# Loading w2 in 2 MB transfers with 16 KB pieces, in the loop of a mixture-of-experts trunk layer

## The chip, the cores and the metric

The kernel runs on one core of one Trainium2 chip. The metric is the device time of one execution in microseconds (us), and lower is better. Three runs gave 1734.09 to 1735.19 us with a median of 1734.9 us. One execution was also profiled; the rows and stretches below come from it.

## What is computed

One layer of a trunk: 256 tokens of 2048 channels in float32. Two attention branches and a gated merge come first, then a router picks two of 16 experts per token, and every expert's weights are read in full:

```python
xt = x.reshape(T, D)                                   # T = 256, D = 2048
combine = grouped_top2_combine(xt, w_router, b_router)
moe = jnp.zeros_like(xt)
for e in range(N_EXPERTS):                             # 16
    he = jax.nn.silu(xt @ w1[i, e]) * (xt @ w3[i, e])  # 2048 -> 1024
    moe = moe + combine[:, e:e + 1] * (he @ w2[i, e])  # 1024 -> 2048
ple = jax.nn.sigmoid(x @ w_ple_gate[i]) * (p[i] @ w_ple[i])
x = layer_norm(ALPHA * x + moe.reshape(B, S, D) + ple, ln2_g[i], ln2_b[i])
```

Each of w1, w3 and w2 is 8 MB per expert, so a pair of experts brings 48 MB.

## The kernel before

Up to about 835 us the kernel computes the projections, both attentions, the merge, the first normalisation, the router and, among the gate of the per-layer embedding, the first pair of experts. From there a loop (`with pe.Fori(0, n_more)`, and one for each engine) runs over the pairs 1 to 7. All engines are programmed by hand with semaphores; no planner orders anything.

For a pair, `pair_steps` on TensorE (line 1026) does: 16 rounds `up` (line 970), eight with w1 and eight with w3, each with one chunk of 1 MB from either expert, 64 token slots an expert, the experts side by side in the two halves of the array; with the first eight rounds it spreads the pair before into the sum (`spread`, line 1013). Then `turn_hidden` (line 997) waits for VectorE's product (line 1394) and transposes the hidden values in eight blocks of 128 columns. Then come eight steps `down` (line 985), each with one w2 chunk of 1 MB from either expert. After the first `down` stands `gather` (line 948), which collects the tokens of the next pair, and after the fourth `spread_matrix`. Each `up` and `down` adds 2 to `weights_used`.

The weights come through 12 slots of 1 MB (8 KB in each of 128 partitions): slots 0 to 5 are the tensor `ring`, 6 is the last third of `QKT`, 7 is `VB`, 8 and 9 lie in XH (shown as XH_too), 10 and 11 in XL (XL_too). In the loop the chunks of a pair take the slots in the order 6, 7, 0, 1, 8, 9, 10, 11, 2, 3, 4, 5, four times over. SyncE issues the 48 transfers of a pair in the order in which they are used (`pair_loads`, line 391): before each it waits until the chunk that held the slot 12 chunks earlier has been used (line 395), and it issues at line 396. `weights_in` has one semaphore per slot, and TensorE waits on it in `pair_arrived` (line 963). A chunk of w1 or w3 is 256 rows of 1024 columns, two neighbouring rows to a partition. A chunk of w2 is 128 rows of 2048 columns, one row to a partition; so every transfer is 128 pieces of 8 KB.

When the last pair is done, TensorE spreads it (line 1019), VectorE adds (line 1376) and takes statistics (line 1415), and the second normalisation writes the output (line 411).

Of the kernel before, what the change touches and what calls it, by code (L numbers as in the profile page):

```python
# [14 lines left out]
P = 128  # L15
SEQ, D, FF, PLE = 256, 2048, 1024, 256
CHUNK, HD, HA, KVA, HB = 64, 64, 16, 2, 16
# [8 lines left out]
TT = SEQ // P  # L26
KT = D // P
PANEL = 512
# [11 lines left out]
RING = 6  # L40
RING_LOOP = 12
# [13 lines left out]
W1C = 8  # L55
PAIR = 2 * 3 * W1C
UPS = 2 * W1C
K_LOOP = K_PG + PAIR + N_PG
# [23 lines left out]
SLOT_OF = slot_order()  # L82
# [6 lines left out]
def landing(k):  # L89

    return 16 * SLOT_OF[:k + 1].count(SLOT_OF[k])


def first_at(u):

    return 2 * u + max(0, u - PG_AHEAD)
# [36 lines left out]
def build(nc, x, p, w_in, w_pa, w_pb, w_o, attn_sinks, relb_table, ln1_g, ln1_b, w_router, b_router,  # L133
          w1, w3, w2, w_ple, w_ple_gate, ln2_g, ln2_b, t5_table, square, bucket, out):
    with ExitStack() as ctx:
        def sb(name, shape, dt=F32):
            return ctx.enter_context(nc.sbuf_tensor(name, shape, dt))

        def sem(name):
            return ctx.enter_context(nc.semaphore(name))  # L140
# [7 lines left out]
        ring = sb("ring", [P, RING, CW])  # L148
        X = sb("X", [P, TT, D])
        XH, XH32 = sb_pair("XH", [P, KT, SEQ], F32R, F32)  # L150
        XL, XL32 = sb_pair("XL", [P, KT, SEQ], F32R, F32)
        WH, WH32 = sb_pair("WH", [P, UBUF, UNIT], F32R, F32)
        WL, WL32 = sb_pair("WL", [P, UBUF, UNIT], F32R, F32)
        biasB = sb("biasB", [P, HB, SEQ])
        QKT = sb("QKT", [P, 24, SEQ])
        KA = sb("KA", [P, KVA, SEQ])
        VA = sb("VA", [P, TT, KVA * HD])
        VB = sb("VB", [P, TT, HB * HD])
        gates = sb("gates", [P, 2, KT, SEQ])
        S = sb("S", [P, 2, 2, SEQ])  # L160
        PT = sb("PT", [P, 2, 4, P])
        ident = sb("ident", [P, P])
# [39 lines left out]
        HS = gates[:, 1, 0:4, :].rearrange("q a b -> q (a b)")  # L202
# [17 lines left out]
        PS = ctx.enter_context(nc.psum_tensor("PS", [P, 8, 512], F32))  # L220
        B_LOGIT, B_PT, B_Y = 4, 6, 7
        B_H1, B_H3, B_Y4 = 0, 2, 4
# [2 lines left out]


        weights_in = [sem(f"weights_in{s}") for s in range(RING_LOOP)]
        weights_used = sem("weights_used")
        wh_ready, wl_ready = sem("wh_ready"), sem("wl_ready")
        units_used = sem("units_used")  # L230
# [59 lines left out]
        def wide(a):  # L290
            return a.rearrange("q a b -> q (a b)")
# [5 lines left out]
        def slot(k):  # L297
            return slot_at[SLOT_OF[k]]

        def slot_kn(k, n):  # L300
            return slot(k).rearrange("q (k n) -> q k n", n=n)


        @block.sync
        def _(sp):
# [30 lines left out]
            for h in range(2):  # L336
                c = slice(h * (D // 2), (h + 1) * (D // 2))
# [12 lines left out]
            k = K_Q  # L350
# [21 lines left out]
            def expert_chunk(pair, c):  # L372

                m, q, e = c // (2 * W1C), c // 2 % W1C, c % 2
                expert = bass.ds(pair * 2 + e, 1)
                if m < 2:
                    return (w1, w3)[m][0][expert, 2 * P * q:2 * P * (q + 1), :].rearrange("e (p k) n -> p e (k n)", k=2), D
                return w2[0][expert, P * q:P * (q + 1), :].rearrange("e (k p) n -> p (e k) n", p=P), D

            for n in range(PG_AHEAD):  # L380
                ple_gate_load(K_PG + n, n)
            k, n = K_MOE, PG_AHEAD
            for c in range(PAIR):
                load(k, *expert_chunk(0, c))
                k += 1
                if c % 2 == 1 and PG_AHEAD <= c // 2 < UPS:
                    ple_gate_load(k, n)
                    k, n = k + 1, n + 1
            assert k == K_LOOP and n == N_PG

            def pair_loads(pair, i):

                for c in range(PAIR):
                    src, width = expert_chunk(pair, c)
                    sp.wait_ge(weights_used, i * PAIR + (PAIR + c - RING_LOOP + 1))
                    sp.dma_start(slot_kn(K_LOOP + c, width), src).then_inc(weights_in[SLOT_OF[K_LOOP + c]], 16)  # L396

            with sp.Fori(0, NPAIR - 1) as i:
                pair_loads(i + 1, i)
# [300 lines left out]
        def _(pe):  # L700
# [57 lines left out]
            for n in range(4 * K_KVA, 4 * K_Q):  # L758
                pe.wait_ge(lo_ready, n + 1)
                unit(n)  # L760
                for h in range(2):
                    k = 2 * n + h
                    for v in range(2):
                        c = UNIT // 2 * h + P * v
# [194 lines left out]
            def pair_slot(it, first, later):  # L959

                return K_MOE + first if it is FIRST else K_LOOP + later

            def pair_arrived(it, first, later):
                k = pair_slot(it, first, later)
                if it is FIRST:
                    arrived(k)
                else:
                    pe.wait_ge(weights_in[SLOT_OF[k]], it(PAIR // RING_LOOP * 16, landing(k) - PAIR // RING_LOOP * 16))

            def up(it, m, c):  # L970

# [13 lines left out]
            def down(it, c):  # L985

                for e in range(2):
                    pair_arrived(it, first_at(UPS) + 2 * c + e, 2 * UPS + 2 * c + e)
                for j in range(NP_):
                    for e in range(2):  # L990
                        k = pair_slot(it, first_at(UPS) + 2 * c + e, 2 * UPS + 2 * c + e)
                        mm = pe.matmul(PS[SLOTS * e:SLOTS * e + SLOTS, B_Y4 + j, :], HT[:, c, SLOTS * e:SLOTS * e + SLOTS],  # L992
                                       slot(k)[:, PANEL * j:PANEL * j + PANEL],
                                       start=(c == 0), stop=(c == W1C - 1), skip_group_check=True)
                mm.then_inc(weights_used, 2)

            def turn_hidden(it):

                for f in range(2):
                    pe.wait_ge(h_ready, it(2, f + 1))  # L1000
                    for b in range(4):
                        mm = pe.transpose(PS[:, B_H1 + f, P * b:P * b + P], HS[:, PANEL * f + P * b:PANEL * f + P * b + P], ident[:, :])  # L1002
                    mm.then_inc(ht_ps, 1)

            def spread_matrix(it):
# [442 lines left out]
```

## Time and profile before

| | before |
|---|---|
| median of 3 runs | 1734.9 us |
| the profiled execution | 1734.88 us |
| its span, first to last instruction | 1732.7 us |
| mean granted TensorE clock | 0.988 of full |
| TensorE busy | 1581.3 us (91%) |
| VectorE busy | 566.7 us (33%) |
| ScalarE busy | 438.7 us (25%) |
| bytes moved | 540.54 MB in 123930 packets |

The page cuts the span into 40 slices of 43.3 us. Its chain follows the work that ended last back from the end, each piece to what released it. A line that names the DMA in it is the time from a transfer's issue to its landing, the time in the queue included. Matmuls are pipelined, so the starts of neighbouring groups say more than their ends.

### The profile page before, as it was taken

Reading aid. Unit: us, or ns where it says so; the run is one execution under the profiler, and the core shown is the slowest. Engines: PE = TensorE matmul, PEld = TensorE weight load, DVE = VectorE, ACT = ScalarE, POOL = GpSimd, SP = SyncE. Lnnn points to the kernel's source line nnn. Section 1 sums busy time; section 2 is a strip of 40 time slices with the busy share of each in tenths; the row PEclk is TensorE's granted clock in tenths of the full one; section 3 lists DMA queues with packets and bytes.
Section 4 is the critical chain, followed back from the end, with each engine's and each line's share of the span. In section 5 each row is a group of like instructions: output and inputs, shape, how many; then the busy total and the mean of one; then the engine's idle time right before and its main releaser. Section 6 shows DMA issues by size and latency. Waiting matters only on the chain.

```text
span 1732.7 us, 22481 instructions
## 1 busy us (share of the span) xinstructions
PE 1581.3 (91%) x8954; PEld 995.4 (57%) x8954; DVE 566.7 (33%) x982; ACT 438.7 (25%) x785; POOL 86.3 (5%) x83
## 2 busy tenths in 40 slices
PE   7999999999999997999997988988979979889885
PEld 7999899999899876565522424324324324243241
DVE  4555566655666666333210011001101100100015
ACT  4444455555555454233000000000000000000001
POOL 1100033222000000000000000000000000000001
PEclk9999999999999998999999999999999999999998
DMA  9755644544565541888999999999999999999993
GB/s 316 251 191 172 194 146 145 183 159 146 206 218 170 194 170 49 339 336 341 405 421 422 421 422 422 422 422 422 422 422 422 422 421 422 422 422 422 422 423 130
DMA packets 123930, 540.54 MB, mean 312 GB/s; under 512 B 11297, under 2 KB 14049, under 8 KB 73953
## 3 DMA queue, kind: packets, MB, share of 16 engines
q1 hardware_dynamic: 122288, 533.36, 78.6%
q0 software_dynamic: 1152, 4.24, 0.7%
q10 hardware_dynamic: 432, 2.16, 0.3%
q8 instruction: 38, 0.62, 0.1%
q14 instruction: 20, 0.16, 0.0%
HBM read 537.58 MB, written 2.15 MB: 311 GB/s over the span
## 4 chain that ended last, share of the span: by engine, by line
PE 65%; DMA 29%; DVE 4%; issue 1%; ACT 1%; SPq 1%; POOL 0%; DVEq 0%; ACTq 0%
DMA XL_too<-in_w 28%; PE PS L727 24%; PE PS L740 12%; PE PS L992 11%; PE PS L979 8%; PE PS L954 4%; PE PS L800 1%; PE PS L821 1%; PE PS L811 1%; PE PS L766 1%; PE PS L1002 1%; SPq L396 0%; PE PS L888 0%; PE PS L749 0%; DVE gates L1396 0%
## 5 line engine op out<-in xcount | busy, mean ns | idle before, releaser
L1083 DVE TENSOR_TENSOR WL<-ring,WH 128x512 fp32r<-128x512 f32 x416 | 290.1, 704 | 265.2 <-ACT WH L472 261.2
L472 ACT CAST WH<-ring 128x512 fp32r<-128x512 f32 x416 | 255.4, 619 | 309.2 <-PE PS L727 168.3
L727 PE MATMUL PS<-XH,WH 128*128 128x256 f32 x1152 | 330.6, 287 | 1.7 <-DVE S L1108 1.7
L727 PE MATMUL PS<-XL,WH 128*128 128x256 f32 x1152 | 327.2, 284 | 0.0
L727 PE MATMUL PS<-XH,WL 128*128 128x256 f32 x1152 | 327.0, 284 | 0.0
L979 PE MATMUL PS<-ring,gates 128*64 128x512 f32 x976 | 229.9, 597 | 34.1 <-DMA ring<-in_w 34.1
L727 PEld LDWEIGHTS PS<-XH,WH 128*128 128x128 f32 x1152 | 222.1, 193 | 7.3 <-issue 4.6
L727 PEld LDWEIGHTS PS<-XH,WL 128*128 128x128 f32 x1152 | 222.2, 193 | 0.0
L727 PEld LDWEIGHTS PS<-XL,WH 128*128 128x128 f32 x1152 | 222.2, 193 | 0.0
L979 PEld LDWEIGHTS PS<-ring,gates 128*64 128x64 f32 x976 | 76.0, 136 | 174.9 <-issue 174.8
L992 PE MATMUL PS<-ring,gates 128*64 128x512 f32 x640 | 146.4, 600 | 9.9 <-DVE gates L1396 8.4
L740 PE MATMUL PS<-WH,XH 128*128 128x512 f32 x320 | 127.1, 397 | 0.9 <-DVE WL L1083 0.9
L740 PE MATMUL PS<-WL,XH 128*128 128x512 f32 x320 | 125.4, 392 | 0.0
L740 PE MATMUL PS<-WH,XL 128*128 128x512 f32 x320 | 125.2, 391 | 0.0
L1376 DVE TENSOR_TENSOR biasB<-PS,biasB 128x512 f32<-128x512 f32 x64 | 44.1, 689 | 240.7 <-PE PS L1019 240.7
L979 PE MATMUL PS<-QKT,gates 128*64 128x512 f32 x200 | 90.5, 595 | 18.6 <-DMA VB<-in_w 18.6
L992 PEld LDWEIGHTS PS<-ring,gates 128*64 128x64 f32 x640 | 47.1, 138 | 95.3 <-issue 93.3
L1394 DVE TENSOR_TENSOR gates<-PS,gates 128x512 f32<-128x512 f32 x16 | 10.3, 686 | 269.1 <-PE PS L979 269.1
L979 PE MATMUL PS<-XL_too,gates 128*64 128x512 f32 x336 | 76.7, 597 | 20.1 <-DMA XL_too<-in_w 20.1
L979 PE MATMUL PS<-VB,gates 128*64 128x512 f32 x200 | 91.1, 598 | 0.0
L979 PE MATMUL PS<-XH_too,gates 128*64 128x512 f32 x336 | 76.7, 597 | 12.5 <-DMA XH_too<-in_w 12.5
L438 POOL TENSOR_SCALAR S<-S,rden 128x128 f32<-128x128 f32 (+1 forms) x64 | 62.8, 991 | 326.4 <-DVE rden L1151 326.4
(194 smaller groups left out, 1352.6 us busy)
## 6 DMA issues: line engine op xcount, KB each, us to landing
ring<-in_w SPq DMA_DIRECT2D x202, 1024.0 KB, 23.5
ring<-in_w_in SPq DMA_DIRECT2D x66, 1024.0 KB, 5.2
XH_too<-in_w SPq DMA_DIRECT2D x58, 1024.0 KB, 23.5
XL_too<-in_w SPq DMA_DIRECT2D x58, 1024.0 KB, 23.5
QKT<-in_w SPq DMA_DIRECT2D x33, 1024.0 KB, 23.4
VB<-in_w SPq DMA_DIRECT2D x33, 1024.0 KB, 25.3
ring<-in_w_o SPq DMA_DIRECT2D x12, 1024.0 KB, 5.0
ring<-in_w_ple_gate SPq DMA_DIRECT2D x12, 1024.0 KB, 5.0
```

The lines of the kernel that those rows point to most:

```text
L438: last = pool.tensor_scalar(S[:, s % 2, sub, 0:kt * P], S[:, s % 2, sub, 0:kt * P], rden[:, s % 2, sub:sub + 1], None, ALU.mult)
L472: act.copy(WH[:, n % UBUF, :], slot(k)[:, UNIT * q:UNIT * q + UNIT]).then_inc(wh_ready, 1)
L727: mm = pe.matmul(o[:, m, :], a, b, start=(first and q == 0 and m % 2 == 0 and i == 0), stop=(last and q == 3 and i == 2), skip_group_check ...
L740: mm = pe.matmul(ps[:, t, :], a, b, start=(first and q == 0 and i == 0), stop=(last and q == 3 and i == 2), skip_group_check=True)
L766: mm = pe.matmul(PS[:, 2 * P_KVA + v, 0:SEQ], a, b, start=(k == 0 and i == 0), stop=(k == KT - 1 and i == 2))
L800: mm = pe.matmul(PS[:, B_LOGIT + sub, 0:keys], QKT[h, 8 * br + i, P * t:P * t + P], rhs, start=True, stop=True)
L811: mm = pe.transpose(PS[:, B_PT, P * n:P * n + P], S[:, s % 2, sub, P * k:P * k + P], ident[:, :])
L954: mm = pe.matmul(o[:, k, :], X[:, t, 2 * P * (k // 2) + k % 2:2 * P * (k // 2 + 1):2], OH[:, t, :, :].rearrange("q e s -> q (e s)"), start ...
L979: mm = pe.matmul(PS[SLOTS * e:SLOTS * e + SLOTS, (B_H1, B_H3)[m] + f, :], XG[:, 2 * c + q, SLOTS * e:SLOTS * e + SLOTS], slot_kn(k, FF)[:, ...
L992: mm = pe.matmul(PS[SLOTS * e:SLOTS * e + SLOTS, B_Y4 + j, :], HT[:, c, SLOTS * e:SLOTS * e + SLOTS], slot(k)[:, PANEL * j:PANEL * j + PANEL],
L1083: dve.tensor_tensor(WL[:, n % UBUF, :], slot(k)[:, UNIT * q:UNIT * q + UNIT], WH[:, n % UBUF, :].bitcast(F32), ALU.subtract).then_inc(wl_r ...
L1376: dve.tensor_tensor(a, PS[:, B_Y4 + j, :], a, ALU.add).then_inc(acc_written, 1)
```

## The change

In the loop a transfer of w2 is 2 MB: 256 rows of one expert, two neighbouring rows to a partition, in one piece of 16 KB that fills two neighbouring slots (2 and 3, 4 and 5, 6 and 7, 0 and 1, 8 and 9, 10 and 11). For that the last third of QKT and VB become neighbours in one tensor QKV. The order of the w2 transfers is: rows 0 to 255 of expert 0, the same of expert 1, the next 256 rows of expert 0, and so on; so two w2 steps use four slots, and the first of the two waits for both transfers. Row 2p of a block lies in the first half of a partition's piece and row 2p + 1 in the second, so a w2 step now takes every second row of 256, and `turn_hidden` transposes every second column of the hidden values to match. The first pair, ahead of the loop, keeps transfers of 1 MB and takes the same rows in each. The w2 transfers have semaphores of their own (`two_in`). A transfer into slots that w2 held waits until all four of their group have been used.

```diff
@@ -152,10 +152,11 @@
-        QKT = sb("QKT", [P, 24, SEQ])
         KA = sb("KA", [P, KVA, SEQ])
         VA = sb("VA", [P, TT, KVA * HD])
-        VB = sb("VB", [P, TT, HB * HD])
+        QKV = sb("QKV", [P, 24 * SEQ + TT * HB * HD])
+        QKT = QKV[:, 0:24 * SEQ].rearrange("q (a b) -> q a b", b=SEQ)
+        VB = QKV[:, 24 * SEQ:].rearrange("q (t d) -> q t d", t=TT)
@@ -225,6 +226,7 @@
+        two_in = [sem(f"two_in{s}") for s in range(0, RING_LOOP, 2)]
@@ -300,6 +302,28 @@
+        def two_slots(k):
+
+            s = SLOT_OF[k]
+            assert s % 2 == 0 and SLOT_OF[k + 1] == s + 1
+            if s < RING:
+                return wide(ring[:, s:s + 2, :])
+            return {6: QKV[:, 16 * SEQ:], 8: wide(XH32[:, :, :]), 10: wide(XL32[:, :, :])}[s]
+
+        W2_AT = 2 * UPS
...
@@ -375,7 +399,15 @@
-                return w2[0][expert, P * q:P * (q + 1), :].rearrange("e (k p) n -> p (e k) n", p=P), D
+                v, half = q // 2, q % 2
+                src = w2[0][expert, 2 * P * v:2 * P * (v + 1), :].rearrange("e (p k) n -> p e (k n)", k=2)
+                return src[:, :, D * half:D * half + D], D
+
+            def two_of_w2(pair, g):
+
+                v, e = g // 2, g % 2
+                expert = bass.ds(pair * 2 + e, 1)
+                return w2[0][expert, 2 * P * v:2 * P * (v + 1), :].rearrange("e (p k) n -> p e (k n)", k=2)
@@ -390,10 +422,20 @@
             def pair_loads(pair, i):
 
-                for c in range(PAIR):
+                for c in range(W2_AT):
                     src, width = expert_chunk(pair, c)
-                    sp.wait_ge(weights_used, i * PAIR + (PAIR + c - RING_LOOP + 1))
+                    before = PAIR + c - RING_LOOP
+                    sp.wait_ge(weights_used, i * PAIR + (before + 1 if before >= PAIR else before // 4 * 4 + 4))
                     sp.dma_start(slot_kn(K_LOOP + c, width), src).then_inc(weights_in[SLOT_OF[K_LOOP + c]], 16)
+                for g in range(W1C):
+                    c = W2_AT + 2 * g
+                    before = PAIR + c - RING_LOOP
+                    if before % PAIR < W2_AT:
+                        sp.wait_ge(weights_used, i * PAIR + (before + 2))
+                    elif g % 2 == 0:
+                        sp.wait_ge(weights_used, i * PAIR + (before // 4 * 4 + 4))
+                    sp.dma_start(two_slots(K_LOOP + c).rearrange("q (e n) -> q e n", e=1),
+                                 two_of_w2(pair, g)).then_inc(two_in[SLOT_OF[K_LOOP + c] // 2], 16)
@@ -965,7 +1007,14 @@
-                    pe.wait_ge(weights_in[SLOT_OF[k]], it(PAIR // RING_LOOP * 16, landing(k) - PAIR // RING_LOOP * 16))
+                    c = k - K_LOOP
+                    each, count = one_landed(c) if c < W2_AT else two_landed(c)
+                    signal = weights_in[SLOT_OF[k]] if c < W2_AT else two_in[SLOT_OF[k - k % 2] // 2]
+                    pe.wait_ge(signal, it(each, count - each))
+
+            def w2_at(c, e):
+
+                return W2_AT + 4 * (c // 2) + 2 * e + c % 2
@@ -985,10 +1034,10 @@
             def down(it, c):
 
                 for e in range(2):
-                    pair_arrived(it, first_at(UPS) + 2 * c + e, 2 * UPS + 2 * c + e)
+                    pair_arrived(it, first_at(UPS) + 2 * c + e, w2_at(c, e))
                 for j in range(NP_):
                     for e in range(2):
-                        k = pair_slot(it, first_at(UPS) + 2 * c + e, 2 * UPS + 2 * c + e)
+                        k = pair_slot(it, first_at(UPS) + 2 * c + e, w2_at(c, e))
@@ -999,7 +1048,7 @@
-                        mm = pe.transpose(PS[:, B_H1 + f, P * b:P * b + P], HS[:, PANEL * f + P * b:PANEL * f + P * b + P], ident[:, :])
+                        mm = pe.transpose(PS[:, B_H1 + f, P * b:P * b + P], HS[:, PANEL * f + 2 * P * (b // 2) + b % 2:PANEL * f + 2 * P * (b // 2 + 1):2], ident[:, :])
```

## Rows read from the trace of the kernel before

**Rows 1.** The page: memory traffic in 40 slices of the span, and the chain's lines.

```profile
GB/s 316 251 191 172 194 146 145 183 159 146 206 218 170 194 170 49 339 336 341 405 421 422 421 422 422 422 422 422 422 422 422 422 421 422 422 422 422 422 423 130
DMA XL_too<-in_w 28%; PE PS L727 24%; PE PS L740 12%; PE PS L992 11%; PE PS L979 8%; PE PS L954 4%; PE PS L800 1%; PE PS L821 1%; PE PS L811 1%; PE PS L766 1%; PE PS L1002 1%; SPq L396 0%; PE PS L888 0%; PE PS L749 0%; DVE gates L1396 0%
```

**Rows 2.** Busy times by stretch, one turn of the loop (first line: the columns).

```profile
core 0: us, PE busy (x) PEld busy (x) DVE busy (x) ACT busy (x) POOL busy (x), PEclk, DMA share, GB/s
1187.38:1306.65 119.27, 104.47 (x474) 40.48 (x475) 11.50 (x22) 5.35 (x7) 0.00 (x0) 1.00 1.01 422
```

**Rows 3.** DMA packets of one turn, 1068.13 to 1187.38.

```profile
DMA packets 6911, 50.33 MB, mean 422 GB/s; under 512 B 768, under 2 KB 768, under 8 KB 768
```

**Rows 4.** DMA packets of 20 to 30 us, and two stretches.

```profile
DMA packets 1956, 3.90 MB, mean 390 GB/s; under 512 B 58, under 2 KB 58, under 8 KB 1955
...
826.00:828.00 2.00, 2.00 (x12) 0.57 (x8) 0.21 (x1) 0.00 (x0) 0.00 (x0) 1.00 1.03 438
```

**Rows 5.** The chain around one pair's turn: start us, us, what.

```profile
1037.96 25.48 DMA XL_too<-in_w
...
1063.58 3.67 PE PS L979 x16
...
1070.46 3.65 PE PS L992 x16
1074.11 7.74 PE PS L954 x64
1081.85 10.45 PE PS L992 x48
...
1092.67 7.04 PE PS L992 x32
```

**Rows 6.** TensorE in order of time: w1 rounds after the first pair, last w2 step.

```profile
876.30 3.65 PE L979 MATMUL PS<-ring,gates 128*64 128x512 f32 x16
...
880.94 3.65 PE L979 MATMUL PS<-XH_too,gates 128*64 128x512 f32 x16
...
1103.34 3.65 PE L992 MATMUL PS<-ring,gates 128*64 128x512 f32 x16 [0.22 <-DMA ring<-in_w]
```

**Rows 7.** SyncE's issues in order of time, from 1070 and from 1075 us.

```profile
1074.14 12.16 SPq L396 DMA_DIRECT2D ring<-in_w  x4
...
1085.47 0.83 SPq L396 DMA_DIRECT2D ring<-in_w  x2
```

**Rows 8.** The chain from the last pair's last w3 chunks on.

```profile
1634.34 25.50 DMA XL_too<-in_w
...
1659.98 3.67 PE PS L979 x16
...
1666.86 5.21 PE PS L992 x16
...
...
1704.55 1.02 ACT gates L686
```

**Rows 9.** A SyncE issue after an empty queue; stretches with columns as in rows 2.

```profile
828.46 0.33 SPq L321 DMA_DIRECT2D VB<-in_w  x1
...
828.00:829.00 1.00, 1.00 (x5) 0.57 (x4) 0.54 (x1) 0.00 (x0) 0.00 (x0) 1.00 0.12 49
829.00:830.00 1.00, 1.00 (x6) 0.83 (x5) 0.75 (x2) 0.00 (x0) 0.00 (x0) 1.00 0.87 147
830.00:831.00 1.00, 1.00 (x6) 0.81 (x6) 0.00 (x0) 0.00 (x0) 0.00 (x0) 1.00 0.67 246
...
1666.86:1672.00 5.14, 5.14 (x17) 1.55 (x17) 1.19 (x6) 0.00 (x0) 0.00 (x0) 0.69 1.02 424
...
1698.00:1699.00 1.00, 1.00 (x8) 0.33 (x6) 0.00 (x0) 0.00 (x0) 0.00 (x0) 1.00 0.31 131
```

**Rows 10.** TensorE's weight loads in one turn, by form.

```profile
L954 PEld LDWEIGHTS PS<-gates,X 128*128 128x128 f32 x64 | 7.6, 196 | 0.8 <-issue 0.8
...
L1002 PEld LDWEIGHTS PS<-ident,gates 128*128 128x128 f32 x9 | 1.0, 140 | 3.7 <-DVE gates L1394 3.7
```

## What the change is predicted to do, and why

> **What bounds the kernel now.** I read the page first, then the stretches by pair, then the chain. The page's slices show memory traffic that changes from slice to slice until about 850 us and is then flat at 422 GB/s to the last slice, and its chain has a w1 or w3 transfer in it for 28% of the span [rows 1]. That flat part is the loop over pairs 1 to 7. One turn of it takes 119.27 us, TensorE is busy for 104.47 us of it, and the DMA share stands at 1.01 [rows 2]. So the loop is held by its transfers: 48 MB a turn, 119.27 / 48 = 2.485 us for each MB. VectorE and ScalarE have 11.5 and 5.4 us of work in a turn and don't matter. In the chain [rows 5] a transfer of 25.48 us ends, TensorE starts 0.14 us later, and the "25.48" is the time in a queue of about ten transfers, not the time of one.
>
> Inside a turn TensorE isn't always waiting. After the last w3 chunk it turns the hidden values, starts the first w2 step at 1070.46, gathers for the next pair for 7.74 us, and runs without a wait until about 1099.7 [rows 5]; it meets the DMA again at the last w2 step [rows 6]. The last pair is different in one way that matters: from 1659.98 on, the end is set by TensorE alone, through eight w2 steps to 1704.55, and then by the final sums and the normalisation, 28.1 us that the change doesn't touch [rows 8].
>
> **What the change removes: packets.** A turn moves 6911 packets, of which 768 are small ones: 16 engines x 48 transfers, one completion each [rows 3]. So an engine sends 8 data packets of 8 KB and one small one per MB. What a packet costs beside its bytes I take from two saturated rates: 390 GB/s while the projection weights come in 2 KB pieces, and 422 GB/s in the loop [rows 2, 4]. Per MB that is 2.689 us for 33 packets an engine against 2.485 us for 9: 0.204 us / 24 = 8.5 ns a packet. With 16 KB pieces, 2 MB take 9 packets an engine where they took 18, so a transfer pair saves 9 x 8.5 = 77 ns, and the 8 of a turn save 0.61 us, 0.038 us per MB of w2. The bounds: no saving at all if the pieces are cut again on the way, and at most the 438 GB/s that two full microseconds near 826 us show [rows 4], which is 2.394 us per MB, or 16 x 0.091 = 1.45 us a turn. Slower pieces of 16 KB I can't exclude outright, but the only two sizes in the trace get faster with size; I take 0.61. The Trainium skill ("DMA: Bandwidth & Descriptors", section "Why small descriptors are slow (HBM only)") puts the fixed part at about 3 cycles a packet; an estimate from its 850 MHz is 3.5 ns, under half of the 8.5 ns that the rates here give. By it a turn would save 0.25 us and the kernel would end near 1736.
>
> **What it adds: TensorE waits for four slots at once.** A w2 step needs rows from both experts. It needed 2 MB; now even steps wait for two transfers of 2 MB, and odd steps find theirs there. The first w2 step so starts when the fourth MB after the last w3 chunk has landed: 1063.44 + 4 x 2.447 = 1073.2, plus 0.14, is 1073.4 against 1070.46, 2.9 us later. On TensorE the gather, the other w2 steps and the next pair's first chunks are queued behind that wait. In a middle pair this costs nothing as long as the DMA queue stays filled, so I follow who waits to issue.
>
> The w2 transfers for the last four slots of a turn are issued by SyncE behind the first group, so after the second w2 step. Before, the first two of those went out at 1074.14, and the second two at 1085.47 [rows 7]. Now both wait until 1073.4 + 3.65 + 7.74 + 3.48 = 1088.3 [rows 5]. What is still queued then ends with MB 12 of w2, landing at 1063.44 + 12 x 2.447 = 1092.8; packets stop about 0.8 us before a landing (in the last pair the landing works out at 1659.85 + 16 x 2.485 = 1699.6, and the share is 0.31 in the microsecond to 1699) [rows 9]. So the transfers run dry at 1092.0 and new ones come at 1088.5. An issue at 828.46 brought data from about 829.1 [rows 9]. The lead is 3.5 us, needed is about 0.7: the queue stays filled, with 2.8 us to spare, where it had over 17.
>
> The later waits are looser. The next pair's w1 chunks 0 to 3 go out after step 3, near 1095.3, and the queue ends at 1102.6; 4 to 7 after step 5, near 1102.7, before 1112.5; 8 to 11 after step 7, near 1109.8, before 1122.5. Steps 6 and 7 start when all w2 has landed, 1102.7, and end at 1109.8; the first w1 chunks wait for TensorE by 2.2 us. TensorE makes that up: while its own pace decides, a w1 round with its spread takes 4.64 us [rows 6], against 4.97 us for 2 MB, 0.33 us gained in each of eight rounds. So a middle turn is 119.27 - 0.61 = 118.66 us. If the cover goes, a dry queue costs at least 1.5 us (below). SyncE issues 8 instructions instead of 16 for w2 and nothing is queued behind them but later loads.
>
> **Edits that cost nothing.** The turn's eight transposes now load every second column. A strided load takes 196 ns in the gather and the plain one 140 ns in the turn [rows 10], so 8 x 56 ns = 0.4 us at most. The 2.9 us wait for MB 4 covers it; if that cover went it would be 0.4 us in the last pair only. The new tensor is a renaming of the same columns. The first pair keeps its 1 MB transfers, with every second row in each; pieces of 8 KB stay pieces of 8 KB.
>
> **The last pair and the sum.** Six turns ahead of it save 6 x 0.61 = 3.7 us, so the last w3 chunk lands at 1659.85 - 3.66 = 1656.2. The w2 group of 4 MB lands 9.8 us later, at 1666.0; the first w2 step starts at 1666.1, against 1666.86 before. So 2.9 of the 3.7 us are given back here. From there to the end of step 7 TensorE needs what it needed: 1704.55 - 1666.86 = 37.7 us [rows 8], which gives 1703.8. Steps 6 and 7 need MB 16, landed at 1695.3, and start at 1696.8: no wait. The end comes 0.75 us earlier: span 1731.95, and with the 2.2 us between span and time (1734.88 and 1732.7, itself the median's 1734.9) 1734.1 us.
>
> The 37.7 us hold a first step of 5.21 us where others take 3.65: the granted clock was 0.69 of full over it (its 1.2 GHz level for part of it), after the short pauses around the turn [rows 8, 9]. The pause before this step grows now, so I keep that cost. Without it, the time is 1732.6. The Trainium skill ("TensorE: Matmul & The Clock Gate", section "HAM oscillation — how this bites in real kernels") says that a wait for a DMA between groups of matmuls lets the clock fall for the group behind it. By that rule all seven first w2 steps would lose about 1.6 us of TensorE time; the trace has one of seven.
>
> **Rivals.**
> 1. The queue runs dry (slower). Place: SyncE's two issues after the second w2 step. Should TensorE's slow clock reach into the gather, or the start of the 2 MB transfers need more lead, the 2.8 us are gone; from then each turn pays. Around 828 us an empty queue moved 49 + 147 + 246 = 442 KB in 3 us, so it lost 2 us, 1.5 us of it after the issue [rows 9]. 7 x 1.5 - 0.75 = +9.8, 1744.6 us; half of that, where only some engines run dry, 1739. For it: 14 us of lead are taken away. Against it: the one slow step cost only 1.56 us, and the clock is back for the gather.
> 2. The pieces are still cut to 8 KB: the change doesn't do what it says. Saved are 8 small packets a turn, 0.07 us; the group wait stays. The last w3 chunk lands at 1659.4, the first w2 step starts at 1669.5, the end is 1707.2: +2.6 us, 1737.5 us. For it: no packet over 8 KB is in the trace, so nothing shows that one exists.
> 3. Long pieces remove more than the count of packets says, up to the 438 GB/s: 6 x 1.45 = 8.7 us, MB 4 of w2 at 1660.7, end at 1698.5: -6.0 us, 1728.9 us. For it: short stretches at that rate exist, at an empty queue's restart. Against it: taking off all nine packets' 8.5 ns leaves 2.409 us per MB, 435 GB/s, which no count of packets can pass.
>
> **Chances.** Forecast 0.56, rival 1 0.2, rival 2 0.12, rival 3 0.12. A measurement of this kernel tells 0.2%, 3.5 us, from no change: faster is below 1731.4, slower above 1738.4. Rival 3 is faster, with a little of the forecast's edge: 0.14. Rival 1 is slower, most of it: 0.2. The rest, 0.66, is the same. The range takes in rival 2, half of rival 1's cost and a part of rival 3: 1730 to 1740.
>
> **What would show it.** In the trace of after: 5120 data packets a turn in place of 6144, and 640 small ones in place of 768; turns of 118.7 us at about 424 GB/s; the first w2 step 2.9 us later after the last w3 chunk's step than before; SyncE's issues for the last w2 group at one time after the second w2 step, and no slice under full DMA share behind them; the last first step at about 1666.1. I am wrong if packets per turn don't fall, if a turn gets longer than 119.3 us (a dry queue), or if the last pair's wait for MB 4 isn't there.

## The result: 0.5% slower, and the profile after

Beside before on the same chips, the changed kernel took 1744.4 us (median of 8 runs, 1740.4 to 1746.8) against 1734.99 us (8 runs, 1733.5 to 1739.7): a ratio of 1.0047, with a 95% interval of 1.0032 to 1.0063. The prediction was 1734.1 us in a range of 1730 to 1740, with the same as the likeliest class. It was wrong: the time lies outside the range and on the slower side.

The page after (memory traffic in 40 slices, the chain by engine and by line):

```profile
span 1739.2 us, 22257 instructions
GB/s 318 249 190 175 193 149 139 193 146 146 222 200 185 192 154 49 338 341 335 405 421 425 417 422 427 415 422 421 422 423 421 423 426 417 422 427 417 422 421 102
PE 74%; DMA 21%; DVE 3%; ACT 1%; issue 1%; SPq 0%; POOL 0%; DVEq 0%; ACTq 0%
```

The loop's traffic was flat at 422 in [rows 1]; now it sways between 415 and 427. The turns of the loop, in columns as in [rows 2], with their sum:

```profile
951.62:1070.97 119.35, 105.04 (x474) 39.63 (x475) 11.50 (x22) 5.35 (x7) 0.00 (x0) 0.99 1.01 421
...
1190.61:1309.31 118.70, 104.88 (x475) 39.20 (x475) 11.51 (x22) 5.35 (x7) 0.00 (x0) 0.99 1.01 422
...
1428.78:1548.42 119.64, 105.40 (x474) 39.78 (x474) 11.50 (x22) 5.35 (x7) 0.00 (x0) 0.99 1.01 422
...
sum 715.77, PE 630.90 PEld 237.07 DVE 69.04 ACT 32.10 POOL 0.00; mean PE 105.15 PEld 39.51 DVE 11.51 ACT 5.35 POOL 0.00
```

Six turns take 715.77 us, 119.30 each. Before, they took 1664.52 - 948.69 = 715.83 us by the starts of the transposes. So nothing is gained, though one turn of the six shows the predicted length. The packets did fall. This is the view of [rows 3] for the turn from 1070.97:

```profile
DMA packets 5763, 50.38 MB, mean 421 GB/s; under 512 B 640, under 2 KB 640, under 8 KB 640
```

5760 were forecast. And this is TensorE in order of time around the last pair's transposes, to be read beside [rows 8]:

```profile
1662.85 3.65 PE L1028 MATMUL PS<-XL_too,gates 128*64 128x512 f32 x16 [1.31 <-DMA XL_too<-in_w]
1667.39 1.34 PE L1051 MATMUL PS<-ident,gates 128*128 128x128 f32 x8 [0.89 <-DVE gates L1443]
1672.65 5.49 PE L1041 MATMUL PS<-ring,gates 128*64 128x512 f32 x16 [3.92 <-DMA ring<-in_w]
```

The first w2 step now waits 3.92 us for its four slots and then takes 5.49 us. In this profile the first step is slow in all seven turns of the loop, where before the change one was.

The profiled execution is 6.5 us longer than before's. Measured from the first pair's transposes: those start 2.6 us later (836.53 against 833.92), ahead of anything the change does in the loop; the first turn is 0.3 longer; the six turns give nothing; and from the last transposes to the end it is 71.81 us in place of 68.18, 3.6 more. The 2.6 us are chance: over the profiles of this case the first pair's transposes start anywhere from 832.4 to 838.8 us, and one of before with only its gather moved has 838.84. A second profile of the changed kernel has 833.76 there, and still a span of 1741.7 us, because its six turns sum to 720.87:

```profile
948.59:1069.66 121.07, 106.70 (x474) 39.95 (x475) 11.51 (x22) 5.35 (x7) 0.00 (x0) 0.97 1.00 417
...
1310.12:1428.78 118.66, 105.00 (x475) 39.20 (x475) 11.51 (x22) 5.35 (x7) 0.00 (x0) 0.99 1.00 419
```

So the turns' length is what varies, between 118.66 and 121.4 us. This second execution, 1743.9 us, stands nearer to the median than the first one, 1741.3: of the 9.0 us by which its span is over before's, 5.0 lie in the six turns and 4.1 behind the last transposes. The hole, a stretch in which the DMA engines run short of work, is plain in the first of these turns. SyncE's issue of the last two w2 transfers, and the traffic around it:

```profile
971.86 0.81 SPq L437 DMA_DIRECT2D ring<-in_w  x2
```

```profile
968.00:970.00 2.00, 2.00 (x12) 0.74 (x13) 1.23 (x1) 0.00 (x0) 0.00 (x0) 1.00 1.02 434
970.00:972.00 2.00, 2.00 (x12) 0.65 (x10) 0.00 (x0) 0.00 (x0) 0.00 (x0) 1.00 0.62 262
972.00:974.00 2.00, 2.00 (x12) 0.72 (x10) 0.00 (x0) 0.00 (x0) 0.00 (x0) 1.00 0.68 156
974.00:976.00 2.00, 2.00 (x12) 0.64 (x10) 0.00 (x0) 0.00 (x0) 0.00 (x0) 1.00 0.91 385
```

The engines start to run out near 970, 21.4 us behind the transposes, almost 2 us before the new transfers are issued at 971.86 (+23.3, counted from the start of the turn's transposes), and the rate is back only after 974.

### The profile page after: what moved, and what is told of

The parts are those of the page before. It is cut to its first block, busy times and chain, and to the rows that moved or that the text cites. A ratio compares the mean times of both kernels' runs of the same rounds, so it can differ in the third digit from the quotient of the medians.

```text
span 1739.2 us, 22257 instructions
## 1 busy us (share of the span) xinstructions
PE 1587.0 (91%) x8954; PEld 991.7 (57%) x8954; DVE 566.5 (33%) x982; ACT 438.7 (25%) x785; POOL 86.2 (5%) x83
## 4 chain that ended last, share of the span: by engine, by line
PE 74%; DMA 21%; DVE 3%; ACT 1%; issue 1%; SPq 0%; POOL 0%; DVEq 0%; ACTq 0%
PE PS L769 24%; DMA ring<-in_w 20%; PE PS L1041 14%; PE PS L1028 13%; PE PS L782 12%; PE PS L996 4%; PE PS L1068 2%; PE PS L842 1%; PE PS L863 1%; PE PS L853 1%; PE PS L808 1%; PE PS L930 0%; DMA X<-in_x 0%; DVE biasB L1425 0%; PE PS L791 0%
## 5 line engine op out<-in xcount | busy, mean ns | idle before, releaser
L1028 PE MATMUL PS<-ring,gates 128*64 128x512 f32 x976 | 229.9, 598 | 28.2 <-DMA ring<-in_w 28.2
L1041 PE MATMUL PS<-ring,gates 128*64 128x512 f32 x640 | 177.3, 632 | 28.3 <-DMA ring<-in_w 27.3
L1028 PEld LDWEIGHTS PS<-ring,gates 128*64 128x64 f32 x976 | 71.7, 136 | 171.9 <-issue 171.8
L1041 PEld LDWEIGHTS PS<-ring,gates 128*64 128x64 f32 x640 | 56.5, 146 | 103.5 <-issue 101.5
L1028 PE MATMUL PS<-QKV,gates 128*64 128x512 f32 x400 | 98.2, 596 | 9.3 <-DMA QKV<-in_w 9.2
L996 PEld LDWEIGHTS PS<-gates,X 128*128 128x128 f32 x576 | 71.1, 203 | 8.1 <-issue 6.5
```

Of the source, the lines that this page charges most:

```text
L996: mm = pe.matmul(o[:, k, :], X[:, t, 2 * P * (k // 2) + k % 2:2 * P * (k // 2 + 1):2], OH[:, t, :, :].rearrange("q e s -> q (e s)"), start ...
L1028: mm = pe.matmul(PS[SLOTS * e:SLOTS * e + SLOTS, (B_H1, B_H3)[m] + f, :], XG[:, 2 * c + q, SLOTS * e:SLOTS * e + SLOTS], slot_kn(k, FF)[:, ...
```

## The experiments

Two theories. **A:** long pieces do save 0.6 us a turn, and the saving is lost since the last two w2 transfers are issued too late, behind the four-slot wait and a first step at a slow clock, so DMA engines run dry. **B:** the long transfers or pieces themselves cost time between transfers, whenever they are issued. Times of issue are given from the start of the turn's transposes; turns are means of the six from the second pair's transposes on.

**The old transfers under the new waits.**

```diff
...
-                    sp.dma_start(two_slots(K_LOOP + c).rearrange("q (e n) -> q e n", e=1),
-                                 two_of_w2(pair, g)).then_inc(two_in[SLOT_OF[K_LOOP + c] // 2], 16)
+                    for half in range(2):
+                        sp.dma_start(slot_kn(K_LOOP + c + half, D),
+                                     two_of_w2(pair, g)[:, :, D * half:D * half + D]).then_inc(two_in[SLOT_OF[K_LOOP + c] // 2], 16)
```

> The changed kernel with each 2 MB transfer of w2 cut into two of 1 MB with 8 KB pieces; order, slots and all waits stay as in the change. Theory A (the packets do save 0.6 us a turn, but the last two w2 transfers of a turn are issued so late, behind the wait for four slots, that some DMA engines run dry for 0.7 us a turn): the w2 group lands 9.94 us after the last w3 chunk in place of 9.78, a turn takes about 119.9 us, and the kernel some 4 us more than the changed one. Theory B (nothing runs dry in a way that counts; long transfers or long pieces themselves cost time between transfers, which eats their saving): with the old transfers a turn takes 119.3 us again and the kernel is no slower than the changed one.

Measured: 1741.9 us against 1734.5, ratio 1.0038 (1.0026 to 1.005). The w2 group lets the first step start 5.41 us behind the transposes (5.25 in the changed kernel: 0.16 us more for 4 MB, as 0.038 us per MB asks), and a turn takes 119.82 us; the holes are there (156 GB/s from 1096 to 1098). Theory B's 119.3 is refuted: with the old transfers the turns are 0.5 us longer than before's, which all lie within 0.15 us of 119.3. Against the changed kernel they say nothing, since its two profiles have 119.30 and 120.15. That the kernel would be 4 us above the changed one didn't come: the ratios' intervals overlap.

**2 MB transfers of two 8 KB pieces.**

```diff
...
-                return w2[0][expert, 2 * P * v:2 * P * (v + 1), :].rearrange("e (p k) n -> p e (k n)", k=2)
+                return w2[0][expert, 2 * P * v:2 * P * (v + 1), :].rearrange("e (k p) n -> p (e k) n", p=P)
...
-                    sp.dma_start(two_slots(K_LOOP + c).rearrange("q (e n) -> q e n", e=1),
+                    sp.dma_start(two_slots(K_LOOP + c).rearrange("q (k n) -> q k n", k=2),
...
-                        mm = pe.transpose(PS[:, B_H1 + f, P * b:P * b + P], HS[:, PANEL * f + 2 * P * (b // 2) + b % 2:PANEL * f + 2 * P * (b // 2 + 1):2], ident[:, :])
+                        mm = pe.transpose(PS[:, B_H1 + f, P * b:P * b + P], HS[:, PANEL * f + P * b:PANEL * f + P * b + P], ident[:, :])
```

> The changed kernel with 2 MB transfers of two pieces of 8 KB per partition (rows p and 128 + p of a block), so the transposes read neighbouring columns again. It tells the size of a transfer from the length of a piece. Theory A: only 8 small packets a turn are saved, so a turn takes 119.8 to 119.9 us, as with 1 MB transfers under the same waits; 6144 data packets a turn; some 4 us slower than the changed kernel. Theory B, if the cost lies in the transfers: a turn of 119.3 to 119.9 us, above the kernel with 1 MB transfers.

Measured: 1743.0 us against 1734.5, ratio 1.005 (1.0035 to 1.0064), turns of 120.0 us. It says the same as the first, and it also clears the strided transposes: they are gone here and nothing got better. But holes lie in both, so the price of the transfer's form is not separated yet.

**Six matmuls in the pause.**

```diff
+                if not first:
+                    for _ in range(6):
+                        pe.matmul(PS[:, B_H3, :], ident[:, :], X[:, 0, 0:PANEL], start=True, stop=True, skip_group_check=True)
                 for c in range(W1C):
                     down(it, c)
```

> The changed kernel with six extra matmuls of 512 columns on TensorE ahead of the first w2 step (into a bank that the gather overwrites), to fill the pause there, about 2.6 us. Theory A: the first w2 step takes 3.65 us again in place of 5.0 to 5.4, the late issue comes 1.4 us earlier, the dry time shrinks from 0.7 to 0.2 us a turn: turns of about 118.9 us, and with the 1.6 us of the last pair the kernel is 3 to 4 us faster than the changed one. Theory B: turns stay near 119.4 us, only the last pair gains, 1.6 us. A third reading, that the pause doesn't cause the slow clock: the first step stays at 5 us and nothing moves.

Measured: 1750.9 us against 1734.5, ratio 1.0089 (1.0071 to 1.0106). A miss in its size: I had priced a matmul of 512 columns at 0.43 us, the pace of pairs that share the array; these took twice that (each leaves two records, so six show as x12):

```profile
1069.82 1.34 PE L1051 MATMUL PS<-ident,gates 128*128 128x128 f32 x8 [0.89 <-DVE gates L1446]
1072.13 5.41 PE L1097 MATMUL PS<-X,ident 128*128 128x512 f32 x12 [0.97 <-DVE gates L1448]
1077.47 3.65 PE L1041 MATMUL PS<-ring,gates 128*64 128x512 f32 x16
```

The first step has its 3.65 us again in all seven turns, so the pause does cause the slow clock; but it starts 2.4 us later, the issue falls at +22.7 to +24.4, and the turns take 121.2 us, with 156 GB/s from 1092 to 1094 in this one. Against the changed kernel the issues are later and the turns longer. Within this profile that order doesn't hold: in the two turns where the extra matmuls were slow too, the issue came at +24.4 and only 25 GB/s moved from 1335 to 1337, and these turns, of 121.2 and 121.1 us, are no longer than the others.

**Three matmuls.**

```diff
-                    for _ in range(6):
+                    for _ in range(3):
```

> As the kernel warm, but with three extra matmuls in place of six: in warm each took 0.87 us and not 0.43, so the six overfilled the pause and made the first w2 step 2.4 us later. Three take 2.6 us of a pause of 3.9 us, and the first step should start with the landing, as in the changed kernel, at full clock. Theory A (the last two w2 transfers are issued too late to keep the DMA engines filled): their issue comes at 20.2 us behind the transposes in place of 21.6, the hole in the traffic shrinks, turns of 118.7 to 119.0 us, and the kernel 3 to 4 us under the changed one. Theory B (long transfers cost time by themselves): 119.3 us a turn, and only 1.6 us less in the last pair.

Measured: 1734.1 us against 1735.4, ratio 0.9992 (0.9982 to 1.0002). The same turn of the loop as above, in order of time, its length, and the issue:

```profile
1070.40 2.84 PE L1097 MATMUL PS<-X,ident 128*128 128x512 f32 x6 [0.97 <-DVE gates L1448]
1073.34 3.65 PE L1041 MATMUL PS<-ring,gates 128*64 128x512 f32 x16
```

```profile
1068.08:1186.78 118.70, 106.84 (x480) 41.16 (x481) 11.51 (x22) 5.35 (x7) 0.00 (x0) 1.00 1.01 424
...
1089.00:1091.00 2.00, 2.00 (x12) 0.72 (x10) 0.00 (x0) 0.00 (x0) 0.00 (x0) 1.00 1.00 426
```

```profile
1088.35 0.81 SPq L437 DMA_DIRECT2D ring<-in_w  x2
```

The first step still starts 5.26 us behind the transposes, as in the changed kernel, but in all seven turns it runs at full clock; the issue comes at +20.3, no stretch is clearly under full rate, and the mean turn is 118.73 us. In one turn the extra matmuls themselves were slow, the step started 6.78 us behind the transposes and the issue came at +21.8; 287 GB/s moved from 1209 to 1211, and even that turn took 118.71. The same transfers, pieces and waits, so theory B falls: three extra matmuls bring the kernel from 0.5% over before to level with it, further than the 3 to 4 us that I had expected.

**The gather ahead of the first step.**

```diff
+                gather(it, 1)
                 for c in range(W1C):
                     down(it, c)
-                    if c == 0:
-                        gather(it, 1)
```

> The changed kernel with the gather of the next pair moved ahead of the first w2 step, so that it covers the wait for four slots. The second w2 step then ends, and the last two w2 transfers are issued, 3 to 4 us earlier. Theory A: no slice under full DMA share behind the second w2 step, turns of 118.7 us, no slow first step, and the last pair ends some 4.5 us earlier than in the kernel before: about 1730 to 1731 us beside 1735 of before. Theory B: turns stay near 119.4 us, the kernel ends at about 1734 to 1735.

Measured: 1733.5 us against 1734.5, ratio 0.999 (0.9981 to 0.9999).

```profile
1066.11:1184.84 118.73, 105.39 (x475) 40.28 (x475) 11.50 (x22) 5.35 (x7) 0.00 (x0) 0.99 1.01 424
...
1085.00:1087.00 2.00, 2.00 (x12) 0.61 (x10) 0.00 (x0) 0.00 (x0) 0.00 (x0) 1.00 1.00 426
```

The two transfers are issued at +17.6 (+19.1 where the gather is slow), and the six turns take 118.72 us. A's turns came; its 4.5 us in the last pair didn't: there the last w2 steps waited for their four slots.

```profile
1694.23 7.09 PE L1041 MATMUL PS<-ring,gates 128*64 128x512 f32 x32 [1.48 <-DMA ring<-in_w]
```

The seventh step starts only when the last 4 MB are in, and both steps are then still to do. A middle turn of this kernel has the same wait, longer, with the steps behind it slow (8.78 us for 7.09), where the DMA hides it:

```profile
1100.74 8.78 PE L1041 MATMUL PS<-ring,gates 128*64 128x512 f32 x32 [2.72 <-DMA ring<-in_w]
```

**The same with a later issue.**

```diff
-                        sp.wait_ge(weights_used, i * PAIR + (before // 4 * 4 + 4))
+                        sp.wait_ge(weights_used, i * PAIR + (before // 4 * 4 + 6))
```

> The kernel gather_first with one number changed: the last two w2 transfers of a turn wait for the third w2 step in place of the second. Pieces, packets, order on TensorE and its pause stay as in gather_first; only the issue moves from about 18 to about 21.3 us behind the transposes (22.7 with a slow first step), where the changed kernel has it. Theory A: the hole of about 2 us with half the traffic is back, turns of 119.2 to 119.6 us, and the kernel is 3 to 5 us slower than gather_first. Theory B or any credit to the order of the gather itself: turns stay at 118.7 us.

Measured: 1739.5 us against 1735.4, ratio 1.0023 (1.0012 to 1.0033). Five of its profile's six turns have the issue at +21.1 and take 118.6 to 118.8 us; in the sixth the gather was slow, the issue came at +22.4 (1209.63), and the turn took 121.88:

```profile
1068.41:1187.20 118.79, 105.39 (x475) 40.34 (x475) 11.51 (x22) 5.35 (x7) 0.00 (x0) 0.99 1.01 423
1187.20:1309.08 121.88, 107.55 (x475) 41.05 (x475) 11.51 (x22) 5.35 (x7) 0.00 (x0) 0.96 1.01 419
...
1207.00:1209.00 2.00, 2.00 (x13) 0.58 (x9) 0.00 (x0) 0.00 (x0) 0.00 (x0) 1.00 1.04 442
1209.00:1211.00 2.00, 2.00 (x12) 0.71 (x10) 0.00 (x0) 0.00 (x0) 0.00 (x0) 1.00 0.99 328
1211.00:1213.00 2.00, 2.00 (x11) 0.48 (x7) 0.00 (x0) 0.00 (x0) 0.00 (x0) 1.00 0.74 270
```

One number in one wait brings 6 us back onto gather_first (1739.5 for 1733.5 us; by the ratios 0.33%, and the intervals are apart). In the profiles 3.2 us of that lie in the late turn and 2.5 behind the last transposes, where the issue is at +22.4 again. My 119.2 to 119.6 for every turn was wrong, since at +21.1 nothing is lost yet.

A hole alone is not the loss, though. The turn behind the late one has its issue at +21.1 and a deep hole, and loses nothing:

```profile
1309.08:1427.78 118.70, 105.15 (x475) 39.77 (x475) 11.51 (x22) 5.35 (x7) 0.00 (x0) 0.99 1.00 419
...
1329.00:1331.00 2.00, 2.00 (x12) 0.72 (x10) 0.00 (x0) 0.00 (x0) 0.00 (x0) 1.00 0.50 213
```

The landings in the trace tell the two apart. A transfer has 16, one for the part of each DMA engine, and TensorE waits for the last. That one came 0.13 us behind the fifteenth for the transfer that ended at 1211.87, and 2.64 us behind it for the next, at 1219.96. So in the late turn one engine fell 2.5 us behind the other 15. In the turn after it those ran dry while the late one still had work, and the gap fell to 1.0 us.

**The move without the change.**

```diff
+                gather(it, 1)
                 for c in range(W1C):
                     down(it, c)
-                    if c == 0:
-                        gather(it, 1)
```

> The kernel before with only the gather moved ahead of the first w2 step. It tells what the move brings without the change. Nothing waits for four slots here, so both theories expect turns of 119.3 us; in the last pair the gather stands on the path either way. Its time should be that of before, 1734 to 1735.5 us. If the move by itself brought gather_first under before, this kernel would come out at 1733.5 or less.

Measured: 1734.4 us against 1735.4, ratio 0.9991 (0.9981 to 1.0001), turns of 119.39 us. The turns show that the move brings nothing there. The time alone can't tell: the ratio is that of gather_first, so by the times gather_first is not shown faster than this kernel without the change. The profiled execution of this one began its loop 5 us late (838.84), which says how much noise the part ahead of the loop carries.

**The first four slots in 1 MB transfers.**

```diff
+        TWO_AT = W2_AT + 4
...
-                for c in range(W2_AT):
+                for c in range(TWO_AT):
...
-                for g in range(W1C):
+                for g in range(2, W1C):
...
-                    if before % PAIR < W2_AT:
-                        sp.wait_ge(weights_used, i * PAIR + (before + 2))
-                    elif g % 2 == 0:
-                        sp.wait_ge(weights_used, i * PAIR + (before // 4 * 4 + 4))
+                    sp.wait_ge(weights_used, i * PAIR + (before + 2))
```

> The changed kernel with the first four w2 slots of a pair loaded in four transfers of 1 MB, in the order in which the steps use them, and the other twelve in six of 2 MB. The first w2 step then waits for 2 MB as before, and the last two transfers are issued after the first and after the second w2 step. Theory A: no pause and no slow first step, no hole, 6 x 0.077 = 0.46 us saved a turn: 118.85 us a turn. In the last pair steps 7 and 8 wait for the last 4 MB, about 1.5 us; so the kernel ends near 1733 us, 2 under before. Theory B: three quarters of the loss of the changed kernel stay, 119.2 us a turn, 1735 or more.

Measured: 1737.1 us against 1735.4, ratio 1.0016 (1.0004 to 1.0029). Five of its profile's six turns take 118.85 to 118.93 us, the predicted 118.85; but the first takes 120.42 and the one ahead of it 115.94 in place of 114.8, without a hole in the traffic (its lowest two microseconds hold 381 GB/s). In the last pair step 7 waited 2.65 us for its four slots, and the two steps then took 8.79 us. So the saving of six long transfers is shown, while the kernel's time is a miss by 4 us. The landings name what lengthened those first turns: the last of a transfer's 16 came 0.88 us behind the fifteenth at 953.61 and 2.46 us behind it at 960.07, and stayed there, so one engine fell behind here too. What held it is not shown. "No slow first step" missed as well: two of the seven took 5.29 and 5.35 us, behind the short pause of 1.08 us.

**Long transfers, short pieces, no hole.** The 2 MB transfers of two 8 KB pieces with the gather first (both edits are above).

> The kernel gather_first with 2 MB transfers of two 8 KB pieces per partition. No hole here, so it prices the parts: if the count of packets saves the time, 8 small packets a turn remain, 0.07 us, and a turn takes 119.2 us; if the number of transfers does, it takes 118.7 as with pieces of 16 KB.

Measured: 1741.8 us against 1735.1, ratio 1.0039 (1.0025 to 1.0052).

```profile
1072.69:1191.97 119.28, 105.32 (x475) 40.07 (x475) 11.51 (x22) 5.35 (x7) 0.00 (x0) 0.99 1.01 422
```

```profile
DMA packets 6783, 50.33 MB, mean 422 GB/s; under 512 B 640, under 2 KB 640, under 8 KB 640
```

All six turns lie between 119.26 and 119.29 us. Against gather_first the pieces differ, 1024 packets a turn, and with them the columns that the transposes read, which two_of_8k cleared; the turn is 0.56 us longer. Halving the number of w2 transfers alone saves about 0.1 us at most; the length of the pieces saves the rest. The kernel's time is further off, 8.4 us over gather_first's: of the 10.0 us between the two profiles 6.0 lie ahead of the loop (838.59 for 832.55), where w1, w3 and w2 come in pieces of 8 KB in both. Why all five runs are that long stays open.

**The last four slots in 1 MB transfers, gather first.**

```diff
+        TAIL_AT = PAIR - 4
+        ONES = [*range(W2_AT), *range(TAIL_AT, PAIR)]
...
-                for g in range(W1C):
+                for g in range(W1C - 2):
...
+                for c in range(TAIL_AT, PAIR):
+                    one(c)
...
-                return W2_AT + 4 * (c // 2) + 2 * e + c % 2
+                return W2_AT + (2 * c + e if c >= W1C - 2 else 4 * (c // 2) + 2 * e + c % 2)
```

Here `one` is the body of the loop over single chunks, with a wait for four slots only where w2 held them in pairs.

> The kernel gather_first with the last four w2 slots of a pair loaded in four transfers of 1 MB in the order in which steps 7 and 8 use them; the twelve before them keep 2 MB. In gather_first TensorE waits for the last 4 MB ahead of step 7 and then has two steps to do. Here step 7 waits for 2 MB and step 8 for the last 2 MB. Six transfer pairs keep their saving: 6 x 0.077 = 0.46 us, so 118.85 us a turn. In the last pair step 8 ends some 3 us earlier than in gather_first, at about 39 us behind the transposes and the final sums at 40. Theory A and the account of the last pair: 1731 to 1732 us, under gather_first by about 2. If the wait for the last four slots were no cost, it would be 1 us slower than gather_first.

Measured: 1731.5 us against 1735.1, ratio 0.9984 (0.9975 to 0.9993): the lowest ratio here. Its interval overlaps that of gather_first, so that it beats that kernel is read from the profile's last pair and not from the times. Its turns take 118.87 us, and in the last pair the steps run through:

```profile
1664.57 7.80 PE PS L1004 x64
1672.37 13.88 PE PS L1049 x64
...
1686.73 14.14 PE PS L1049 x64
```

The eight steps end at 1700.9, 39.1 us behind the transposes; in gather_first it was 1701.3 - 1659.64 = 41.7, in the changed kernel 1711.0 - 1667.39 = 43.6.

**The changed kernel again.** No edit.

> The changed kernel once more, beside before on this chip, for a second profile. Theory A: turns between 118.7 and 120 us that differ from one to the next with the time of the late issue (21.5 us behind the transposes and more), a mean near 119.4; 7 of 7 first w2 steps slow; the kernel 7 to 10 us over before.

Measured: 1744.8 us against 1735.1, ratio 1.0062 (1.0048 to 1.0076); its turns and its hole are shown above. Its first step takes 6.65 us in the turn with the hole, so the issue waits until +23.3.

## Why the prediction was wrong, step by step

- **Packets.** Right: 5763 a turn for 5760. The 8.5 ns a packet, from the rates for 2 KB and 8 KB pieces, held for 16 KB: the first step of a pair can start 9.78 us after the last w3 data, as worked out, and gather_first, warm3 and one turn in six of each profile of the changed kernel have the 118.7 us. Against its twin with 8 KB pieces, gather_first saves 0.56 us a turn. By the 3.5 ns a packet estimated from the Trainium skill ("DMA: Bandwidth & Descriptors", section "Why small descriptors are slow (HBM only)") it would have been 0.25; the measurement decides. Rival 2's "no packet over 8 KB is in the trace" was a misreading: the page of before has the line `q8 instruction: 38, 0.62, 0.1%`, 38 packets with 0.62 MB, 16 KB each, though none of the weights.
- **The four-slot wait.** Right: the first step starts 2.9 us later against the transposes than before.
- **"The queue stays filled, with 2.8 us to spare."** This step failed. It had three errors. First, the slow clock: I kept it for the last pair but worked out the issue at +20.2 with a step of 3.65 us. With the pause it took 4.96 to 6.65 us, in 14 turns of 14 over both profiles, so the issue came at +21.6 to +23.3. The rule of the Trainium skill ("TensorE: Matmul & The Clock Gate", section "HAM oscillation — how this bites in real kernels"), which I weighed and set aside since one turn of seven showed it, was the right one. Second, the end of the queue: I took the landing of the last queued transfer, +24.7, less 0.8. A landing is that of the slowest engine; the traffic already falls from about +21.4 on, and the last row of [rows 9], 131 GB/s in the microsecond to 1699, said that the engines don't stop together. By the landings the first of the 16 was 2.0 us ahead of the last in the loop of before. Third, the 0.7 us from issue to first data: what counts is the full rate, and behind 828.46 that took till past 830 [rows 9].

  The first error decided: warm3 has the issue where it was forecast, at +20.3, and loses nothing. The other two made the margin too wide. Issues at +21.1 lost nothing. Of the 20 turns with 16 KB pieces and an issue at +21.6 or later, in both profiles of the changed kernel, warm, warm3 and gather_first_late, three lost nothing (+21.6, +21.7 and +21.8). The other seven with issues up to +21.95 lost 0.3 to 2.0 us, the ten with issues from +22.1 on 1.3 to 3.2 us, but for one: +22.5 cost 0.4 us in one turn where +22.4 cost 3.1 in another.
- **The turns.** 118.66 predicted; 119.30 and 120.15 in two profiles. Rival 1 named the place, the cause and the sign, at a chance of 0.2 and at 1.5 us a turn; the two profiles lost 0.6 and 1.5. Its 1739 to 1744.6 us holds the measured 1744.4, near its upper end; the 1.5 us a turn behind that end are what the second profile lost.
- **The last pair.** Right in mechanism: 2.9 us are lost to the group wait, and the slow first step stays. In size it was nearly so: from the first step's start to the end of the eighth it took 1710.97 - 1672.65 = 38.3 us where I kept 37.7, by a first step of 5.49 us for 5.21 and a break of some 0.3 us ahead of the seventh, for which I had found no wait. That wait costs most once the rest is repaired: gather_first ends its steps 2.6 us behind tail_of_ones by it.
- **Strided transposes.** Right, nothing: 1.34 us for 1.25.

What is shown by an experiment that changes one thing: the piece length saves 0.56 us a turn (gather_first against its 8 KB twin), the pause causes the slow step (warm, warm3), the late issue causes the loss (gather_first_late). A hole can cost the turn more than the bytes it is short of: in the late turn 328, 270 and 401 GB/s for 422 over six microseconds are 0.53 MB, 1.3 us, and the turn lost 3.1. The landings show one engine of the 16 falling 2.5 us behind in it. What stays open is why that one engine got its new work so late, in this turn and in the hybrid's first ones, and the 5 to 6 us by which executions differ ahead of the loop.

## What to carry to other kernels

Larger transfers buy a few nanoseconds a packet and pay in grain: everything that waits for a buffer now waits for a group of them, the engine that computes and the queue that refills. Before merging transfers, follow the last refill of the group against the time when the first DMA engines run out, with some 3 us in hand (here +17.6 to +19.1, against holes from +21.4 on), and give the new wait work to cover it; here the gather did both. And keep the last group of a phase in small transfers, since only its last piece stands on the path.

## What was unexpected of the hardware

- A pause of about 3.9 us ahead of the first w2 step put it at the lower clock in 14 turns of 14 (granted clock 0.72 from 956 to 962 us); 2.8 us of extra matmuls in it brought all seven first steps of a profile back to 3.65 us (warm3). Pauses of 1.3 us, in every w1 and w3 round, never did it, but one of 1.08 us ahead of the first w2 step did, in one turn of seven before the change and in two of the hybrid's seven.
- In gather_first_late, what a late refill cost was set by the DMA engine that falls furthest behind: in the turn that lost 3.1 us the last of the 16 landings went from 0.13 to 2.64 us behind the fifteenth. The next turn had a deeper hole, 213 GB/s over two microseconds, and lost nothing.
- Packets, not transfers, carry the cost at a full queue: eight transfers fewer a turn took 0.03 to 0.11 us off the turn (119.28 for 119.31 and 119.39), 1024 packets fewer 0.56 us.
